# Output projection in two token passes, with the residual and modulation of the first part beside the second pass; mask rows in one load

## The diff under test

The output projection's 48 groups are put in another order: first the 512 columns of group 0 and the 64 sample columns of group 2 for all 16 blocks, then group 1 for all 16 (`WOJ`). All eight weight units stay in SBUF for both passes, four in the ring and four in `WX`. Beside the second pass VectorE and ScalarE do residual, statistics and modulation of the first pass's columns, whose result goes into the projection's own inputs `MTA` and `MTG`, column for column behind their last use; `H2T` is gone. The FFN's first 16 groups take the columns of groups 0 and 2 for units 0 to 3, while the second part's residual and statistics are done; its modulation comes before groups 16 to 23. x is loaded again in 32 loads of 512 columns, through three buffers (six after the second pass), and one for the sample columns. In the input projection the mask rows come in 1 load in place of 16, and VectorE builds the mask and sink tables after its normalising of v instead of ahead of it. The host gives the mask rows already repeated (`mrepD`, 64 by 32).

```diff
+    WOJ = [(m, gi) for m in range(16) for gi in (0, 2)] + [(m, 1) for m in range(16)]
...
+    def f1_job(G):
+
+        if G < 16:
+            return G // 2, 2 * (G % 2)
+        return (G - 16, 1) if G < 24 else (G // 3, G % 3)
...
-        e.dma_start(out=sinkP, in_=sink_d.partition_broadcast(128)).then_inc(ld_sink, 16)
-        e.dma_start(out=sinkS, in_=sinkS_d).then_inc(ld_sink, 16)
-        e.dma_start(out=blk0, in_=blk0_d).then_inc(ld_sink, 16)
         e.dma_start(out=vgain, in_=vgain_d.partition_broadcast(128)).then_inc(ld_vg, 16)
         e.dma_start(out=wsT_f, in_=wsT_d).then_inc(ld_ws, 16)
         e.dma_start(out=tri, in_=tri_d).then_inc(ld_ws, 16)
         e.dma_start(out=blkm[0:64, :], in_=blkmask_d).then_inc(ld_mrep, 16)
-        for b_ in range(16):
-            e.dma_start(out=mrep[b_ * 4:(b_ + 1) * 4, :, :], in_=wsT_d[0:4, :, 0:4]).then_inc(ld_mrep, 16)
-        e.wait_ge(tab_v, 6)
+        e.dma_start(out=mrep[0:64].rearrange("p a b -> p (a b)"), in_=mrep_d).then_inc(ld_mrep, 16)
+        e.dma_start(out=sinkP, in_=sink_d.partition_broadcast(128)).then_inc(ld_sink, 16)
+        e.dma_start(out=sinkS, in_=sinkS_d).then_inc(ld_sink, 16)
+        e.dma_start(out=blk0, in_=blk0_d).then_inc(ld_sink, 16)
+        e.wait_ge(tab_v, 3)
...
+        e.wait_ge(wo_mm, 1)
+        e.wait_ge(at_oc, 8)
+        e.wait_ge(sm_mt, 1)
+        e.wait_ge(st_gv, 16)
+        e.dma_start(out=xC, in_=xT[:, TP:TM].rearrange("(k p) t -> p k t", p=128)).then_inc(ld_xC, 16)
+        for i in range(32):
+            kc, sl = i % 16, XCS[i]
+            o = 512 * (i // 16)
+            if XCP[i] is not None:
+                e.wait_ge(rs_x, XCP[i] + 1)
+            if sl >= 3:
+                e.wait_ge(wo_mm, 48)
+            e.dma_start(out=xc[sl], in_=xT[kc * 128:(kc + 1) * 128, o:o + 512]).then_inc(ld_xc[sl], 16)
...
-                e.wait_ge(wo_mm, 30 + 6 * f)
-            elif f == 4:
-                e.wait_ge(wo_mm, 1)
-                e.wait_ge(at_oc, 8)
-                e.wait_ge(sm_mt, 1)
-                e.wait_ge(st_gv, 16)
-            elif f == 5:
-                e.wait_ge(md_d, 16)
-                e.wait_ge(md_a, 16)
+                e.wait_ge(wo_mm, 34 + 2 * f)
+            elif f < 6:
+                e.wait_ge(md_a, 32)
+                e.wait_ge(md_d, 2)
...
+        for i in range(4):
             ring_load(pos_wo(i), wout_d[i])
+        e.wait_ge(wo_mm, 1)
+        e.wait_ge(at_oc, 8)
+        e.wait_ge(sm_mt, 1)
+        for i in range(4):
+            e.dma_start(out=WX[i], in_=wout_d[4 + i], max_dma_last_dim=4096).then_inc(ld_wx[i], 16)
...
-        e.wait_ge(ld_sink, 48)
-        e.tensor_scalar(nsinkP, sinkP, -1.0, None, ALU.mult).then_inc(tab_v, 1)
-        e.tensor_scalar(nsinkS, sinkS, -1.0, None, ALU.mult).then_inc(tab_v, 1)
-        e.tensor_scalar(mrow[0:1, :], ones_b[0:1, :], blk0[0:1, 0:1], -1.0, ALU.mult, ALU.mult).then_inc(tab_v, 1)
...
-        e.wait_ge(ld_ws, 32)
-        e.tensor_tensor(WsT, wsT_f, tri.unsqueeze(1).broadcast_to([128, 8, 128]), ALU.mult).then_inc(ws_v, 1)
-        e.wait_ge(ld_mrep, 272)
-        e.tensor_tensor(Wblk[0:64].rearrange("p h (b i) -> p h b i", b=16),
-                        mrep[0:64].unsqueeze(2).broadcast_to([64, 8, 16, 4]),
-                        blkm[0:64].rearrange("p (b i) -> p b i", b=16).unsqueeze(1).broadcast_to([64, 8, 16, 4]),
-                        ALU.mult).then_inc(ws_v, 1)
 
         e.wait_ge(ld_vg, 16)
-        e.wait_ge(tab_v, 6)
+        e.wait_ge(tab_v, 3)
         for it in range(20):
...
+        e.wait_ge(ld_ws, 32)
+        e.tensor_tensor(WsT, wsT_f, tri.unsqueeze(1).broadcast_to([128, 8, 128]), ALU.mult).then_inc(ws_v, 1)
+        e.wait_ge(ld_mrep, 32)
+        e.tensor_tensor(Wblk[0:64].rearrange("p h (b i) -> p h b i", b=16),
+                        mrep[0:64].unsqueeze(2).broadcast_to([64, 8, 16, 4]),
+                        blkm[0:64].rearrange("p (b i) -> p b i", b=16).unsqueeze(1).broadcast_to([64, 8, 16, 4]),
+                        ALU.mult).then_inc(ws_v, 1)
+        e.wait_ge(ws_v, 2)
         e.wait_ge(gv_o, 20)
-        e.wait_ge(ws_v, 2)
+        e.wait_ge(ld_sink, 48)
+        e.tensor_scalar(nsinkP, sinkP, -1.0, None, ALU.mult).then_inc(tab_v, 1)
+        e.tensor_scalar(nsinkS, sinkS, -1.0, None, ALU.mult).then_inc(tab_v, 1)
+        e.tensor_scalar(mrow[0:1, :], ones_b[0:1, :], blk0[0:1, 0:1], -1.0, ALU.mult, ALU.mult).then_inc(tab_v, 1)
...
+        def residual(i):
+
+            kc, h = i % 16, i // 16
+            x1 = OT[:, kc, 512 * h:512 * h + 512]
+            e.scalar_tensor_tensor(x1, x1, cm[:, kc, 0:1], RB2[:, 0:512], ALU.mult, ALU.mult).then_inc(rs_d, 1)
+            e.wait_ge(rs_d, i + 1)
+            e.wait_ge(ld_xc[XCS[i]], 16 * XCN[i])
+            e.tensor_tensor(x1, x1, xc[XCS[i]], ALU.add).then_inc(rs_x, 1)
+
+        def modulate2(i):
+            kc, h = i % 16, i // 16
+            if i >= 2:
+                e.wait_ge(md_a, i - 1)
+            e.tensor_tensor(tmpb[i % 2], OT[:, kc, 512 * h:512 * h + 512], RB3[:, 0:512], ALU.mult).then_inc(md_x, 1)
+
+        def b4(ap):
+            return ap.rearrange("p k (b t) -> p k b t", t=4)
...
+        for i in range(16):
+            residual(i)
+        x1c = OT[:, :, TP:TM]
+        e.tensor_tensor(x1c, x1c, RB2[:, 512:576].unsqueeze(1).broadcast_to([128, 16, TS]), ALU.mult).then_inc(rs_c, 1)
+        e.wait_ge(rs_c, 1)
+        e.tensor_tensor(b4(x1c), b4(x1c), per_row(cm[:, :, 1:17]), ALU.mult).then_inc(rs_c, 1)
+        e.wait_ge(rs_c, 2)
+        e.wait_ge(ld_xC, 16)
+        e.tensor_tensor(x1c, x1c, xC, ALU.add).then_inc(rs_c, 1)
         e.wait_ge(cst2, 2)
...
+        e.wait_ge(rb3_a, 1)
+        for i in range(16):
+            modulate2(i)
+        e.tensor_tensor(tmC, x1c, RB3[:, 512:576].unsqueeze(1).broadcast_to([128, 16, TS]), ALU.mult).then_inc(md_c, 1)
+        e.wait_ge(md_c, 1)
+        e.tensor_tensor(b4(tmC), b4(tmC), per_row(a2[:, :, 1:17]), ALU.mult).then_inc(md_c, 1)
+        e.wait_ge(md_c, 2)
+        for h, T in enumerate((MTA, MTG)):
+            e.tensor_tensor(b4(T[:, 8, :, 0:TS]), b4(tmC[:, 8 * h:8 * h + 8, :]), per_row(modT[:, 48 + 8 * h:56 + 8 * h, 1:17]),
+                            ALU.add).then_inc(md_d, 1)
...
+        e.wait_ge(rb2_a, 2)
+        for j in range(8):
+            if j < 6:
+                for kc in RSB[j]:
+                    residual(16 + kc)
+            if j == 7:
+                e.wait_ge(rb3_a, 2)
+                for kc in range(4):
+                    modulate2(16 + kc)
+            ffn1_square(2 * j)
+            ffn1_square(2 * j + 1)
+        for kc in range(4, 16):
+            modulate2(16 + kc)
 
...
+        def x1_square(i):
+            kc, o = i % 16, 512 * (i // 16)
+            e.wait_ge(rs_x, i + 1)
+            if i >= 2:
+                e.wait_ge(x1_ss, i - 1)
+            e.activation(sq1[i % 2], OT[:, kc, o:o + 512], AF.Square).then_inc(x1_sq, 1)
+            e.dma_start(out=yT[kc * 128:(kc + 1) * 128, o:o + 512], in_=OT[:, kc, o:o + 512]).then_inc(st_x1, 16)
+
+        def modulate2(i):
+            kc, h = i % 16, i // 16
+            e.wait_ge(md_x, i + 1)
+            e.activation((MTA if kc < 8 else MTG)[:, 4 * h:4 * h + 4, kc % 8, :], tmpb[i % 2].rearrange("p (t c) -> p t c", t=4),
+                         AF.Identity, bias=modT[:, 48 + kc, 0:1], scale=a2[:, kc, 0:1]).then_inc(md_a, 1)
+
+        for it in range(32):
+            out_evict(it)
+        e.wait_ge(wo_ss, 32)
+        e.activation(RB2[:, 0:512], ps[5], AF.Ln, scale=1.0 / D, bias=epsT).then_inc(rb2_l, 1)
+        e.activation(RB2[:, 512:576], ps[6][:, 0:TS], AF.Ln, scale=1.0 / D, bias=epsT).then_inc(rb2_l, 1)
+        e.wait_ge(rb2_l, 2)
+        e.activation(RB2, RB2, AF.Exp, scale=-0.5).then_inc(rb2_a, 1)
+        for m in range(16):
+            out_evict(32 + m)
+            if m < 8:
+                x1_square(2 * m)
+                x1_square(2 * m + 1)
+            if m == 8:
+                e.wait_ge(rs_c, 3)
+                e.activation(sqC, OT[:, :, TP:TM], AF.Square).then_inc(x1_sqc, 1)
+                e.dma_start(out=yT[:, TP:TM].rearrange("(k p) t -> p k t", p=128), in_=OT[:, :, TP:TM]).then_inc(st_x1, 16)
+            if m == 9:
+                e.wait_ge(x1_ss, 16)
+                e.activation(RB3[:, 0:512], ps[5], AF.Ln, scale=1.0 / D, bias=epsT).then_inc(rb3_l, 1)
+                e.wait_ge(x1_ssc, 1)
+                e.activation(RB3[:, 512:576], ps[6][:, 0:TS], AF.Ln, scale=1.0 / D, bias=epsT).then_inc(rb3_l, 1)
+                e.wait_ge(rb3_l, 2)
+                e.activation(RB3, RB3, AF.Exp, scale=-0.5).then_inc(rb3_a, 1)
+            if m >= 10:
+                for i in range(3 * (m - 10), min(16, 3 * (m - 9))):
+                    modulate2(i)
         e.wait_ge(wo_ss, 48)
-        for gi, (o, n) in enumerate(GROUPS):
...
+        e.wait_ge(rs_d, 16)
+        e.wait_ge(rs_c, 1)
```

(215 more changed lines are left out.)

38 lines of the change are left out of this document (8 added, 30 removed).

## The computation

```python
def trunk_layer(x, c, attend, ...):
    sh_m, sc_m, gt_m, sh_f, sc_f, gt_f = adaln_params(c, w_ada, b_ada)
    h = rmsnorm(x, g_pre_mix) * (1 + sc_m) + sh_m
    q, k, v, gu, gv = jnp.split(h @ w_in, SPLITS, axis=-1)
    ...
    attn_out = attend(q, k, v)
    gmlp_out, v_rows = gmlp_spatial_gate(jax.nn.gelu(gu), jax.nn.gelu(gv), gmlp_w_s, gmlp_b_s, gmlp_v_gain)
    merged = jnp.concatenate([rmsnorm(attn_out, g_attn_out), rmsnorm(gmlp_out, g_gmlp_out)], axis=-1)
    x = x + gt_m * rmsnorm(merged @ w_out, g_post_mix)
    h = rmsnorm(x, g_pre_ff) * (1 + sc_f) + sh_f
    f = jnp.square(jax.nn.relu(h @ w_ff1)) @ w_ff2
    x = x + gt_f * rmsnorm(f, g_post_ff)
```

## The kernel as it stood

| what | value |
|---|---|
| median of 3 runs | 1779.2 us (1779.04 to 1780.01) |
| the profiled execution: its time, its span | 1778.82 us, 1777.3 us |
| busy share of the span: PE, DVE, ACT, POOL | 84%, 34%, 24%, 9% |
| 200 to 280 us: PE busy, PEclk | 62.44 of 80 us, 0.89 |
| 360 to 480 us: PE busy, PEclk | 96.03 of 120 us, 0.67 |
| 600 to 680 us: PE, ACT and DVE busy, PEclk | 80.00, 24.04, 0.00 of 80 us, 1.00 |
| 700 to 770 us: PE, ACT and DVE busy, PEclk | 13.79, 30.42, 56.83 of 70 us, 0.50 |
| 1000 to 1300 us: PE busy, PEclk | 300.00 of 300 us, 1.00 |
| xc<-xT loads | x16, 544.0 KB, 13.4 us to landing |
| ring<-wout_u loads | x8, 1024.0 KB, 9.3 us to landing |

### Profiler output for the unedited kernel

How to read it: one execution, slowest core, us unless ns; L and a number is a source line. 1 busy time by engine, 2 the same in 40 slices (tenths; PEclk the granted TensorE clock), 3 DMA queues, 4 the chain that set the end, 5 groups by cost and what they waited for, 6 DMA issues and landing times.

```text
span 1777.3 us, 30026 instructions; the slowest of 8 cores (1763.5 to 1777.3 us)
## 1 busy us (share of the span) xinstructions
PE 1489.5 (84%) x11348; PEld 815.1 (46%) x11348; DVE 602.3 (34%) x1474; ACT 424.6 (24%) x866; POOL 152.3 (9%) x196
## 2 busy tenths in 40 slices
PE   2356969988667995249999999999999999999992
PEld 1135857555544442024444444444444444444452
DVE  0041135346982005742200242232332422323354
ACT  2342122344663333431132101101001011010132
POOL 1000123000000000000000000000000000000024
PEclk9987989995557996569999999999999999999996
DMA  9999967876665437514545445445454454444149
GB/s 212 218 164 163 168 108 117 140 118 111 111 108 144 68 70 153 220 30 71 94 72 93 73 72 93 73 71 96 72 95 72 72 95 72 72 71 72 24 57 145
DMA packets 90524, 184.36 MB, mean 104 GB/s; under 512 B 5984, under 2 KB 13008, under 8 KB 90384
## 3 DMA queue, kind: packets, MB, share of 16 engines
q0 software_dynamic: 77488, 149.43, 52.5%
q1 hardware_dynamic: 10592, 24.09, 4.8%
q10 hardware_dynamic: 2304, 8.91, 1.2%
HBM read 304.54 MB, written 18.31 MB: 182 GB/s over the span
## 4 chain that ended last, share of the span: by engine, by line
PE 70%; DVE 9%; DMA 8%; issue 4%; SPq 4%; ACT 1%; POOL 1%; DVEq 0%; POOLq 0%; another core or an unknown queue 0%; ACTq 0%
PE ps L1300 27%; PE ps L1311 27%; PE ps L1263 7%; DMA ring<-wada_u 5%; PE ps L1126 4%; DVE S L639 2%; DMA XT<-xT 2%; PE ps L1119 2%; SPq L354 2%; DVE rtm L721 1%; DVE tmpb L740 1%; DVE OT L724 1%; DMA mrep<-wsT 1%; SPq L340 1%; PE ps L1031 1%
## 5 line engine op out<-in xcount | busy, mean ns | idle before, releaser
L1300 PE MATMUL ps<-H2T,fring 128*128 128x512 bf16 (+1 forms) x3072 | 475.7, 318 | 36.8 <-ACT H2T L979 36.8
L1311 PE MATMUL ps<-HID,fring 128*128 128x512 bf16 (+3 forms) x3072 | 482.1, 318 | 0.0
L1300 PEld LDWEIGHTS ps<-H2T,fring 128*128 128x128 bf16 x3072 | 231.3, 98 | 280.9 <-issue 40.6
L1311 PEld LDWEIGHTS ps<-HID,fring 128*128 128x128 bf16 x3072 | 238.6, 98 | 236.3 <-issue 1.2
L767 DVE TENSOR_TENSOR ACC<-ps,ACC 128x512 f32<-128x512 f32 (+2 forms) x336 | 170.9, 533 | 240.8 <-PE ps L1311 240.8
L988 ACT ACTIVATE rl<-ps 128x512 f32<-128x512 f32 (+1 forms) x192 | 84.0, 471 | 690.9 <-PE ps L1300 690.6
L756 DVE TENSOR_TENSOR HID<-rl 128x512 bf16<-128x512 f32 (+1 forms) x192 | 97.3, 534 | 385.0 <-ACT rl L988 385.0
L1119 PE MATMUL ps<-ring,HT 128*128 128x256 bf16 (+1 forms) x1008 | 117.9, 281 | 16.9 <-ACT gtmp L858 10.6
L431 POOL DMA_DIRECT2D fring<-wff_u x64 | 47.4, 740 | 900.5 <-PE ps L1300 366.1
L1119 PEld LDWEIGHTS ps<-ring,HT 128*128 128x128 bf16 (+1 forms) x1008 | 101.5, 102 | 31.9 <-issue 19.0
L1031 PE MATMUL ps<-siluT,ring 128*128 128x17 bf16 x1344 | 42.0, 174 | 70.8 <-DMA ring<-wada_u 67.9
(11 more groups left out here) (176 smaller groups left out, 1028.5 us busy)
## 6 DMA issues: line engine op xcount, KB each, us to landing
fring<-wff_u POOLq DMA_DIRECT2D x64, 1024.0 KB, 8.6
ring<-wada_u POOLq DMA_DIRECT2D x42, 1024.0 KB, 16.1
ring<-win_u POOLq DMA_DIRECT2D x12, 1024.0 KB, 11.5
XT<-xT SPq DMA_DIRECT2D x16, 608.0 KB, 37.0
xc<-xT SPq DMA_DIRECT2D x16, 544.0 KB, 13.4
yT<-OT ACTq DMA_DIRECT2D x16, 544.0 KB, 12.7
ring<-wout_u POOLq DMA_DIRECT2D x8, 1024.0 KB, 9.3
fring<-wada_u POOLq DMA_DIRECT2D x6, 1024.0 KB, 8.5
```

The source lines that it names most:

```text
L1300: i = e.matmul(ps[FBANK[(1, G)]][:, 0:n], w[:, kc, j % 2, :], H2T[:, kc, o:o + n], start=kc == 0, stop=kc == 15)
L1311: i = e.matmul(ps[FBANK[(2, G)]][:, 0:n], w[:, k8, (m % 4) * 128:(m % 4 + 1) * 128], HID[:, (g * 8 + k8) % 16, o:o + n], start=k8 == 0, st ...
```

## Measured

Run time went down by 2.7%.

The changed kernel takes 1731.61 us, the median of 4 runs (1729.57 to 1733.68), against 1779.55 us (1779.04 to 1780.01) for the kernel before beside it. The ratio is 0.9731, with a 95% interval of 0.9714 to 0.9748: 48 us faster. The forecast was 1714 us, 1702 to 1730, so the direction held and about 17 us of the gain are missing. Executions in which the cores of one die ran at a lower granted clock than the others are left out of all times and ratios.

The account below looks back on a forecast made before the run. TensorE was taken to bound output projection and FFN, nearly idle for 97.6 us between them. From 1779 us, 58 for the overlaps and 9 for the mask rows came off, 2 for the clock went on: 1714 us, range 1702 to 1730.

Parts of the forecast that it names:

- The mask rows: Input projection: VectorE starts about 30 us sooner; TensorE regains its 10.6 us wait and little else, a 9 us gain.
- The second pass: Output projection: the first part's residual, 1.5 us a step and 25 us in all, fits under 59 us of matmuls.
- only 13.5 us stay exposed: Projection stage: first statistics about 6 us, samples' square 1.5, last modulations 2 and added ones-matmuls 4 stay exposed.
- slow x loads through three buffers: Projection's second pass: a risk that would push the time up, given no size.
- The FFN's first groups: FFN's first 16 groups, 31 us: turns of VectorE and ScalarE, then the last modulations, leave 26 us exposed.
- 2 us for the clock: After the new short stalls: a low granted clock adds 2 us, from 1712 to 1714 us.
- The wait ahead of the 17th group: FFN, after the last statistics: 16 modulations of about 0.8 us leave TensorE idle for some 12 us.
- The feared slower outcome: FFN granted about 0.93 of the clock instead of 1.00: 75 us lost against 65 won, 1790 us; slower 0.01.

## Review

### Why the direction was right and the time was missed

**The main cause of the gain.** The gain comes mainly from residual, statistics and modulation running beside matmuls instead of between two matmul stages. Before, 97.6 us passed between the projection's last matmuls and the FFN's first, with VectorE and ScalarE working through 1088-column rows. With two passes this work runs beside matmuls: from the projection's first matmul to the FFN's first it takes 154.0 us instead of 224.3. The FFN gives 32.3 us back, since its first 16 groups now share their time with the second part. With the FFN's groups put behind the second part again the kernel took 1743.62 us, 0.9792 of the kernel before against 0.9731, so this second overlap is worth 11 us. The mask rows alone, on the kernel before, gave a ratio of 0.9937, 11.2 us. If the parts add up, that leaves 48 - 11 = 37 us for the projection part and, without its FFN overlap, 26 for the first; the stages of the kernel without the FFN overlap give 24 for it on the slowest core (224.3 to 200.3 us).

**The mask rows: about the right size, partly by luck.** The forecast was that VectorE starts about 30 us sooner and TensorE gets back 9 us, from a wait of 10.6 us that ended at ScalarE's `gtmp`. With this part alone VectorE started 24.9 us sooner on core 0, and the gain was 11.2 us (7.5 to 14.9). But the wait of 10.6 us was read on core 0 alone. It was 0 to 2.7 us on the other seven, and yet the projection started 11.0 us earlier by the median core, as waits for weights shrank too: on core 3 from 8.5 to 2.2 us for the input units and from 8.8 to 0 around the adaLN units. So the size was met in part by a route that the forecast did not have; why the waits for weights shrank stays open.

**The second pass: the failed step.** The forecast was that the residual of the first part, 1.5 us a step, fits under a pass of 59 us, and that only 13.5 us stay exposed in the whole stage. That makes a stage of 224.3 - 97.6 + 13.5 = 140.2 us. It measured 154.0. Two elementwise operations of 0.75 and 0.69 us were a little above the estimate of 0.65, and where x was there a step took the 1.5 us; what was missing was the DMA. In this pass the kernel also loads the FFN's first four weight units and stores x1; the DMA engines stand at nine tenths or more nearly throughout, and x loads of 256 KB land after 9.0 us through three buffers. VectorE waits 23.7 us for them, and four of these loads, 36.9 us from issue to landing, stand on the chain that ends the stage. With only those weight loads moved later (behind groups 42 to 45) the x loads landed after 4.1 us, VectorE waited 5.6 us, the stage took 140.3 to 141.1 us on all cores, as forecast, and the kernel took 1715.21 us, a ratio of 0.9657: 13.2 us better than the change as made. With five x buffers instead of three and the weights as they were it took 1719.91 us, 0.9683, 8.5 us better; with x loads 3 to 15 cut to 8 KB they still landed after 7.7 us and the kernel took 1721.59 us, 0.9693, 6.8 us better. The forecast named slow x loads through three buffers as a risk, but gave them no time in the sum: that is the term it had at nothing. The waits came mainly from the weight traffic beside the x loads; three buffers and the bytes of x itself added to them, and each of these alone recovers a part of the same loss.

The Trainium skill, "DMA: Bandwidth & Descriptors", section "Issuing engines are not separate DMA queues", says that transfers started by ScalarE, SyncE and GpSimd run on the same 16 engines and interleave. This case agrees: x comes from SyncE's queue and the weights from GpSimd's, and yet x landed in 9.0 us beside them and in 4.1 us with them moved later.

**The FFN's first groups: right mechanism, size too small.** The forecast was 26 us exposed there, and 2 us for the clock. From the FFN's first matmul at 698.2 us to its 17th group at 762.3 it took 64.1 us, where these 16 groups are 31.4 us of matmuls: 32.7 exposed. The groups by line of the changed kernel, core 3, 697 to 765 us:

```profile
L1416 PE MATMUL ps<-MTA,fring 128*128 128x512 bf16 (+1 forms) x135 | 22.9, 316 | 18.0 <-ACT GU L1030 18.0
...
L1030 ACT ACTIVATE GU<-tmpb,modT,a 128x512 bf16<-128x512 f32 x9 | 7.0, 810 | 0.9 <-DVE tmpb L754 0.7 <-issue 0.2
...
L1375 PE MATMUL ps<-sq,ones_b 128*128 128x512 bf16 x16 | 6.0, 378 | 9.3 <-ACT sq L1024 9.3
```

The wait ahead of the 17th group, from the same core's timeline:

```profile
745.98 0.40 PE L1416 MATMUL ps<-GU,fring 128*128 128x64 bf16 x8
762.26 3.57 PE L1416 MATMUL ps<-MTA,fring 128*128 128x512 bf16 x8 [15.89 <-ACT GU L1030]
```

TensorE waits 18.0 us for modulations, 2.1 of it before the first group, and 9.3 for squares. The wait ahead of the 17th group was put at 12 us and is 15.9. The sixteen last modulations take 16.4 us (745.5 to 761.9) where 12.8 were counted. One is 0.81 us on ScalarE, as counted; what the count left out are the two ReLU groups among them, with VectorE's squaring behind these (2.1 us between the fourth modulation and the fifth), and the start of the chain on VectorE. The rest of the 32.7 us are the matmuls with ones (6.0 us busy) and the slow start of the first group: it began near 1.2 GHz after the short wait (granted clock 0.55 from 698.1 to 701.5 us), and its 16 matmuls took 5.1 us, against 3.45.

**The clock: no part of the miss.** The feared slower outcome was an FFN granted about 0.93 of the clock without the pause ahead of it. From 1000 to 1300 us the changed kernel was granted 1.00, as before. From the FFN's 17th group to its last first-layer matmul it takes 1563.7 - 762.3 = 801.4 us; before, 833.2 less the 31.4 us of 16 groups is 801.8. Both stretches begin with a group at half the clock behind a pause (before, 0.50 from 777.9 to 782.0 us). The windows of the changed kernel, core 3, behind its two pauses (the granted clock is the third figure from the end):

```profile
698.10:701.50 3.40, 3.31 (x9) 1.30 (x10) 1.31 (x3) 0.00 (x0) 0.00 (x0) 0.55 0.42 154
762.30:766.00 3.70, 3.70 (x9) 1.25 (x10) 0.00 (x0) 0.00 (x0) 1.48 (x2) 0.50 0.25 27
```

In the second pass the granted clock fell too (0.81 from 646 to 659 us), but there the chain runs through the x loads and not through TensorE's matmuls.

**The sum.** By the stages of the slowest cores the forecast gives a span of 1777.3 - 9 - 84.1 + 28 = 1712.2 us: start at 544.7, projection 140.2, FFN 861.2, the rest 166.1. Measured were 544.2, 154.0, 865.5 and 168.3, together 1732.0: 0.5 us less at the start, 13.8 more in the projection stage, 4.3 more in the FFN and 2.2 more behind it, where the cores of one execution differ by as much. The waits for x in the projection stage are thus the main part of the 19.8 us.

### What to carry to other kernels

When work is moved beside a matmul stage, its loads move with it, and so do the loads that the stage's freed buffers release: sum the bytes of all queues over the new stretch before taking durations from rows of the old one. A prefetch that has slack, like weights that are first needed after the stage, should start behind the loads that the path waits for; here this one number was worth 13.2 us. And read waits on more cores than the slowest: one core's wait of 10.6 us was 0 to 2.7 us on the other seven, yet the mask rows alone brought the output projection's start forward by 11.0 us by the median core.

### What the runs showed of the hardware

- A small load has no fast lane: on one core loads of 8 KB took 7.7 to 9.4 us to land among full DMA engines and 1.6 to 2.6 us where the engines' busy share dipped to two to five tenths. Loads of 256 KB took 4.1 us in a stretch with the weights moved later.
- With five buffers instead of three an x load landed no sooner on the slowest core (9.7 against 9.0 us), and the weights beside it landed later (20.0 against 15.8 us); VectorE's wait still shrank from 23.7 to 13.3 us.
- A pause of 2.1 us in TensorE's work ahead of the FFN's first group was followed by 3.4 us at a granted clock of 0.55, and its 16 matmuls took 5.1 instead of 3.45 us. In the projection's second pass, with waits of 2.2 and 3.2 us at 651 to 656 us, the granted clock of 646 to 659 us was 0.81.
- Half the columns are not half the time on ScalarE: a modulation of 1024 columns took 1.24 us and one of 512 columns 0.81; a square of 1088 columns took 1.11 us and one of 512 columns 0.63. Both pairs give 0.83 to 0.84 ns a column, and so, estimated from them, about 0.38 and 0.20 us for each instruction whatever its length.
